# Filler products of TensorE at four waits of a two-layer trunk with experts

### What is the reference?

```python
# layer 0
h = rms_norm(x, l0_norm_attn)
x = x + hybrid_a_b_mixer(h, ...)    # h @ w_in (1024 x 2304); 4 pairs of differential heads + 8 windowed heads; @ w_out
x = x + swiglu(rms_norm(x, l0_norm_ffn), ...)         # D_FF = 2816
# layer 1
h = rms_norm(x, l1_norm_attn)
x = x + mla_mixer(h, ...)           # low-rank q and kv, 16 heads of 96, dense over chunks; @ w_out
x = x + moe_swiglu(rms_norm(x, l1_norm_ffn), ...)     # top 2 of 8 experts, D_FF_EXPERT = 3584
```

```python
s = jnp.einsum('bqhd,bkhd->bhqk', qb, k).astype(jnp.float32) * scale
p = masked_softmax(s, chunk_causal_mask(b, seq))
return jnp.einsum('bhqk,bkhd->bqhd', p.astype(v.dtype), v)
```

### What was edited?

Filler counts become different for the two attentions: in the first (`AB`) step 0 has nine products for three and step 4 has seven for one; those of the second (`C`) stay. Three `idle_clock` products of 256 columns are placed between the transposes of `x` and the input projection. Twelve `keep_clock` products into bank 6 are placed at the head of `last_heads`.

```diff
-FILL = (3, 3, 3, 3, 1)
+FILL = {"AB": (9, 3, 3, 3, 7), "C": (3, 3, 3, 3, 1)}
...
-            def idle_clock(b, n):
+            def idle_clock(b, n, w=COLS):
                 for _ in range(n):
-                    pe.matmul(bank(b), idle[:, 0:P], idle, start=True, stop=True)
+                    pe.matmul(bank(b)[:, 0:w], idle[:, 0:P], idle[:, 0:w], start=True, stop=True)
...
-                    if i < len(FILL):
-                        keep_clock(2, FILL[i])
+                    if i < len(FILL[kind]):
+                        keep_clock(2, FILL[kind][i])
                     if i + 2 < 8:
                         scores(i + 2)
                     transposes(2 * i)
...
                     transpose_half(x, t, g, 2 * t + g)
+            idle_clock(7, 3, SEQ)
...
             def last_heads():
 
+                keep_clock(6, 12)
                 pe.wait_ge(qk_normed, 8)
                 pe.wait_ge(qkT_ready, 13)
```

### Where does the old version spend its time?

The page is one execution under the profiler, slowest core; times in us unless marked ns, Lnnn a source line. Parts: engine busy times, 40 slices in busy tenths (PEclk is TensorE's granted clock), DMA queues, the critical chain, the costliest instruction groups (busy, mean ns, idle before and its releaser), DMA issues.

```text
span 1276.0 us, 21967 instructions
## 1 busy us (share of the span) xinstructions
PE 1217.1 (95%) x9348; PEld 591.8 (46%) x9348; DVE 527.1 (41%) x1091; ACT 331.9 (26%) x648; POOL 60.7 (5%) x87
## 2 busy tenths in 40 slices
PE   8978999999979999999999999999989999999986
PEld 6757888888768623333433333332223333333321
DVE  5967665565776521421321224122222141413313
ACT  7466555445765200120200101011010011101001
POOL 4310000000520000000000000000000000000000
PEclk8989999999999999999999999999999999999998
DMA  9403555554502799999999999999999999999995
GB/s 345 177 25 114 190 192 182 185 188 143 202 6 99 313 384 391 413 377 421 419 421 421 421 420 420 420 421 420 420 421 421 420 420 421 420 419 421 421 420 210
DMA packets 58662, 413.52 MB, mean 324 GB/s; under 512 B 6848, under 2 KB 6992, under 8 KB 9280
## 3 DMA queue, kind: packets, MB, share of 16 engines
q1 hardware_dynamic: 57744, 411.20, 79.6%
q0 software_dynamic: 528, 0.79, 0.5%
q10 hardware_dynamic: 288, 0.08, 0.0%
HBM read 411.00 MB, written 1.05 MB: 323 GB/s over the span
## 4 chain that ended last, share of the span: by engine, by line
PE 80%; DVE 7%; DMA 5%; ACT 3%; SPq 3%; issue 1%; POOL 0%; DVEq 0%; ACTq 0%
PE PS L2239 36%; PE PS L2249 17%; PE PS L1744 6%; PE PS L1746 6%; PE PS L1745 6%; DMA homes<-in_expert_tiles 4%; SPq L484 3%; PE PS L2158 2%; PE PS L2136 2%; DVE w_lo L1095 1%; PE PS L1812 1%; PE PS L1857 1%; DMA ring<-in_dense_tiles 1%; PE PS L1765 1%; ACT arena L720 1%
## 5 line engine op out<-in xcount | busy, mean ns | idle before, releaser
L2239 PE MATMUL PS<-homes,arena 128*32 128x512 f32 x4704 | 512.7, 593 | 8.5 <-DMA homes<-in_expert_tiles 4.7
L2239 PEld LDWEIGHTS PS<-homes,arena 128*32 128x32 f32 x4704 | 151.8, 110 | 363.5 <-issue 338.6
L2249 PE MATMUL PS<-homes,arena 128*32 128x512 f32 x2352 | 261.0, 593 | 11.1 <-DMA homes<-in_expert_tiles 11.1
L1644 DVE SCALAR_TENSOR_TENSOR arena<-arena,PS 64x256 f32<-64x256 f32 x126 | 52.1, 414 | 395.9 <-ACT arena L1031 393.9
L1031 ACT ACTIVATE arena<-PS 64x512 f32<-64x512 f32 x63 | 37.2, 590 | 491.2 <-PE PS L2239 491.2
L2249 PEld LDWEIGHTS PS<-homes,arena 128*32 128x32 f32 x2352 | 74.0, 110 | 191.5 <-issue 162.1
L1744 PE MATMUL PS<-w_hi,hT_hi 128*128 128x512 f32 (+2 forms) x372 | 142.8, 384 | 6.9 <-DVE w_lo L1095 4.9
L1746 PE MATMUL PS<-w_hi,hT_lo 128*128 128x512 f32 (+2 forms) x372 | 140.4, 377 | 0.0
L1745 PE MATMUL PS<-w_lo,hT_hi 128*128 128x512 f32 (+2 forms) x372 | 140.1, 377 | 0.0
L1095 DVE SCALAR_TENSOR_TENSOR w_lo<-ring,gains,w_hi 128x512 fp32r<-128x512 f32 (+3 forms) x152 | 98.6, 712 | 24.0 <-ACT w_hi L675 23.9
L675 ACT ACTIVATE w_hi<-ring,gains 128x512 fp32r<-128x512 f32 (+3 forms) x152 | 92.1, 681 | 46.3 <-PE PS L1746 41.9
(11 more groups left out here) (214 smaller groups left out, 842.1 us busy)
## 6 DMA issues: line engine op xcount, KB each, us to landing
homes<-in_expert_tiles SPq DMA_DIRECT2D x336, 1024.0 KB, 22.5
ring<-in_dense_tiles SPq DMA_DIRECT2D x49, 1024.0 KB, 4.8
ring<-in_dense_tiles SPq DMA_DIRECT2D x6, 512.0 KB, 6.5
ring<-in_dense_tiles SPq DMA_DIRECT2D x2, 832.0 KB, 4.2
x_res<-in_x SPq DMA_DIRECT2D x2, 512.0 KB, 4.5
out<-x_res SPq DMA_DIRECT2D x4, 256.0 KB, 3.0
ring<-in_dense_tiles SPq DMA_DIRECT2D x2, 256.0 KB, 7.5
rope<-in_rope POOLq DMA_DIRECT2D x2, 72.0 KB, 7.7
```

Source lines behind the costliest of these rows:

```text
L1644: ins = v.scalar_tensor_tensor(out=act_exp[64 * j:64 * (j + 1), g, :], in0=gate[0:64, g, c], scalar=1.0, in1=PS[0:64, GU_BANKS[k][g], c], ...
L2239: ins = pe.matmul(PS[GROUP * q:GROUP * (q + 1), GU_BANKS[k][g], :], xT[:, cc, o + g * GROUP:o + (g + 1) * GROUP], w[:, q * COLS:(q + 1) * ...
L2249: ins = pe.matmul(PS[GROUP * q:GROUP * (q + 1), 3 + g, :], tokens_T(k, c, q // 2, g), w[:, q * COLS:(q + 1) * COLS], start=k == 0 and c == ...
```

### What were the times without the change?

| what | value |
|---|---|
| time, median of 3 runs (lowest, highest) | 1274.57 us (1272.36, 1275.77) |
| the profiled execution: its time, its span | 1277.93 us, 1276.0 us |
| TensorE busy, share of the span | 1217.1 us, 95% |
| mean granted TensorE clock | 0.986 of full |
| granted clock at 8 to 10, 12 to 18, 18 to 20 us | 1.00, 0.50, 0.99 |
| granted clock at 74 to 76, 76 to 78, 78 to 86, 86 to 88 us | 1.00, 0.52, 0.50, 0.92 |
| granted clock at 94 to 96, 96 to 98, 98 to 100, 100 to 102 us | 1.00, 0.64, 0.51, 1.00 |
| granted clock at 360 to 362, 362 to 364, 364 to 366, 366 to 368 us | 1.00, 0.70, 0.50, 0.95 |
| VectorE busy at 76 to 88 us, ScalarE busy in the same 12 us | 6.65 us, 7.25 us |
| three `idle_clock` products of 512 columns | 1.47 to 5.75 us, 4.28 us in all |
| sixteen query transposes (L2072) at 356.64 us, granted clock 1.00 | 1.95 us |
| TensorE idle before step 4's first transposes, at 95.48 us | 1.94 us |
| chain of work that ended last, 22 to 69 us | VectorE nearly throughout |

### What was expected?

The prediction took TensorE at half clock after waits as the bound. Terms of 2.5, 0.9, 1.4 and 0.2 us summed to 5.0, less half a microsecond: 4.5 us, so 1270.1 us, range 1266.5 to 1273.8.

### Faster or slower?

The kernel needs nearly the same time, 0.25% less.

Over 20 executions of each kernel the changed one takes a median of 1273.38 us (1269.87 to 1279.09) and the one before 1277.22 us (1272.27 to 1279.17). The ratio is 0.9975 with a 95% interval of 0.9964 to 0.9987, which is 3.2 us less (1.7 to 4.6); the two medians by themselves lie 3.8 us apart. The three runs known beforehand had a median of 1274.57 us, lower than the 20 together, so the forecast is best read as its difference: 4.5 us.

What follows compares the result with a forecast made beforehand.

Steps and rivals of the forecast that it cites:

- the sum: Gains at the four waits add to 5.0 us, less half a microsecond for fillers that do not hold the clock: 4.5 us.
- the four places: TensorE waits: before the first weights 2.06 us, first attention's step 0 2.07, step 4 1.94, before last query transposes 3.91.
- the first attention's term: First attention: fillers hold the clock, bringing 2.5 us at step 0 and 0.9 us at step 4.
- the last query transposes' term: Second layer's last query transposes: 3.23 us become about 1.8, all on the chain, bringing 1.4 us.
- The clock falls after a wait, and fillers inside the wait hold it: At four TensorE waits the clock falls to 0.50 for 3 to 10 us; products added inside keep it up.
- the way to the other side: Fillers fail or move the clock's fall later, delaying scores and first products: 1276 us; slower by over 0.3% given 0.06.
- The first wait: Wait before the first weights: VectorE's chain from 22 to 69 us leaves perhaps 0.2 us from 2.4 us of faster TensorE.
- Nothing downstream absorbs it: After the attentions: the dense feed-forward and the experts start earlier by the whole gain.
- The likeliest case: Whole kernel: faster by over 0.3%, given 0.56; within 0.3% was given 0.38.

### Why the direction was right and two terms of the sum were not

The measured gain is 3.2 us (ratio 0.9975, 0.9964 to 0.9987) of 1277 us, and as far as can be measured it comes from one of the four places: the twelve filler products ahead of the second layer's last query transposes. Alone they make the kernel 4.5 us faster (2.8 to 6.1, from 5 executions), and together with the products ahead of the first weights 3.6 us (2.2 to 5.0). The first attention's fillers alone bring 0.9 us (a loss of 0.8 to a gain of 2.7), and those ahead of the first weights nothing (0.5 us slower, with an interval from 0.8 faster to 1.8 slower).

The step of the prediction that failed is its sum: the first attention's term was put at 3.4 us and measured 0.9, and the last query transposes' term was put at 1.4 us and measured 4.5. That the sum of 4.5 us came as near to 3.2 us as it did is luck: one term was too large and the other too small. Measured alone, the parts add up to 4.9 us, so in the changed kernel they also take something from each other, within their intervals.

Point by point:

- *The clock falls after a wait, and fillers inside the wait hold it.* Right. Over the eight traces, the clock fell behind the unfilled wait in four of four at step 0 of the first attention, in five of five at step 4, in four of four ahead of the last query transposes, and in two of four ahead of the first weights; behind the same waits with fillers in them it fell in none of four, three, four and four. The fillers also fitted the waits: six at step 0 left 0.69 us of 2.07, and twelve at the transposes, alone, left 1.15 us of 3.91. Only the three products of 256 columns were priced too high, at 2.1 us; they took 1.46 us.
- *The first attention would bring 3.4 us (2.5 at step 0, 0.9 at step 4).* This term was mis-sized: the two together measured 0.9 us, step 0's alone 1.8 us (0.6 to 3.1), and the changed kernel is no faster than the one without any of them (0.9975 against 0.9972). The work itself was won: in the trace of the changed kernel TensorE was 3.5 us ahead at 93 us. But the next wait, 1.99 us for ScalarE at 98 to 100 us, was left without fillers; the clock fell behind it to 0.50 until about 111 us, and at 349 us 0.5 us of lead was left. With three more fillers in that wait the fall came later and was shorter, and the lead at 347 us was 2.6 us; with the first attention's fillers alone the fall was as short and the lead 3.9 us. So in these three traces it was the length of the fall that decided, and the split work of ScalarE and VectorE did not take the lead. Over the executions, however, the three more fillers brought nothing (0.9976 against 0.9975), so it is not shown that this fall is the reason for the small gain in the median. Second, the loss to be won back was taken from one execution in which the clock was low for 10 us; in another trace, of a kernel with the first attention unchanged, it was low for 3 us, and the last value products started at 108.07 us and not at 110.94. The prediction had named this as the way to the other side, that the fall moves to a later stretch; it took only 0.5 us off the whole sum, for fillers that do not hold the clock.
- *The last query transposes would bring 1.4 us.* This term was too small. For the trace that it was read from, the local size was right: sixteen transposes took 3.23 us, and 1.92 us with the fillers. But there the clock came back just behind the transposes. In two of the four traces without these fillers the fall went on: the transposes took 3.62 us and the scores behind them 1.91 us for 1.06, which is some 2.6 us. Besides, the kernel before has a second fall, at 390 us, behind a wait of 1.63 us, which costs it some 1.7 us. The stretch from the second layer's first head transposes to the experts shows both: it takes 84.3 us in the two traces that have these fillers and not the first attention's, where neither fall is there; 86.9 us in two without them, where only the first fall is there; 87.3 us in the kernel before and one more, where both are. That is 2.6 to 3.0 us, about twice the forecast. The fillers are not shown to prevent the second fall, as two traces without them lack it too. In the two traces that have both sets of fillers the clock fell at 354 to 360 us, ahead of the twelve products, and again from 385 us on, behind the wait of 1.62 us, and the stretch takes 87.6 us: the gain is then lost. Why an unchanged wait of 1.96 us before 356 us has a fall behind it in these two executions and not in the other six, the runs do not settle.
- *The first wait would bring 0.2 us.* No gain could be measured (ratio 1.0004), and the reason held: with the clock at 1.00 from 12 to 18 us VectorE's busy time there was 4.63 us for 4.64. The attention behind it began 0.7 us earlier, but it began as early in a trace without these products, in which the clock did not fall there.
- *Nothing downstream absorbs it.* Not quite: from the first gather to the last scatter the eight executions took 828.3 to 829.8 us, the kernel before the shortest. So 0.1 to 1.5 us of the lead is given back where the expert weights come at 420 GB/s, and not in the order of the lead: the execution with 5.9 us of it gave back 0.6 us, one with 3.4 us gave back 1.5, one with 0.9 us gave back 0.8.
- *The likeliest case was a gain above 0.3%.* This rested on the sum above and on taking the clock as a fixed property of the kernel. It is a spread: the changed kernel's 20 executions lie between 1269.9 us at a mean clock of 0.998 and 1279.1 us at 0.989. A straight line through them has 0.33 us of time for each us at half clock (that is, 2 x (1 - mean clock) x span). The Trainium skill ("TensorE: Matmul & The Clock Gate", Part 1: The HAM clock gate) says that the number of slow products at the start differs from run to run of one kernel. The eight traces here are at 1.00 until 10 us and show such a difference at waits behind it. The Trainium skill, on the same page (Terms), puts the penalty of half clock at half of the throttled time. Here the measurement gives a third; that other engines end last during part of the low stretches would explain it, but was only argued.

### What carries over to other kernels?

In this kernel filler products were worth most in the longest wait, and what they won in the others could be lost again behind a later wait. So look for the next unfilled wait of 1.5 to 2 us before counting a gain, and count up to the end of the stage. Where the time depends on when the clock falls, one trace is one draw: read the mean clock of many executions, and treat a fall seen in one trace as a probability. Fillers in three further waits here brought nothing measurable on top of those in the one that was 3.9 us long.

### What did the runs show of the hardware?

- The same wait does and does not make the granted clock fall. The wait of 1.62 us late in the second layer's attention had a fall behind it in four traces of eight; the wait of 1.95 us before the second layer's first query transposes had one in two of eight. Ahead of the first weights, unfilled in four traces, waits of 2.06 and 3.01 us had one and waits of 1.73 and 2.46 us had none. The wait of 3.91 us had one in all four traces in which it was unfilled (transposes of 3.2 to 3.6 us).
- A fall lasts differently in the same place: in the first attention some 10 us in three traces without step 0's fillers and some 3 us in a fourth.
- With the wait at step 4 filled, the fall that the five other traces have behind it, beginning at 93 to 97 us, was absent, and one began at 99 to 106 us in all three traces that had these fillers, and in none of the five others.
